# Moving the first norm's work between TensorE, VectorE, ScalarE and GpSimd

**Profiler page.** The page is one execution under the profiler, slowest core; times in us unless marked ns, Lnnn a source line. Parts: engine busy times, 40 slices in busy tenths (PEclk is TensorE's granted clock), DMA queues, the critical chain, the costliest instruction groups (busy, mean ns, idle before and its releaser), DMA issues.

```text
span 3002.7 us, 47236 instructions
## 1 busy us (share of the span) xinstructions
PE 2676.9 (89%) x14033; PEld 2311.5 (77%) x14035; DVE 1838.8 (61%) x3121; ACT 1503.6 (50%) x2613; POOL 868.4 (29%) x615
## 2 busy tenths in 40 slices
PE   3899999999999996899999699749999999999950
PEld 3899888999888885788888588638788888888740
DVE  6688788666677675545441244467866635375858
ACT  5555666666445443434442222226756634375754
POOL 5544555555222211344434111101211111111110
PEclk8999999999999997999999899869999999999985
DMA  6122222000000002444433443428977846486988
GB/s 246 56 63 67 59 58 59 28 25 26 20 18 15 10 11 82 138 132 132 139 113 116 138 168 140 154 102 330 385 284 288 314 147 224 140 314 251 378 318 326
DMA packets 191339, 451.53 MB, mean 150 GB/s; under 512 B 36366, under 2 KB 86582, under 8 KB 189196
## 3 DMA queue, kind: packets, MB, share of 16 engines
q1 hardware_dynamic: 172236, 389.46, 37.1%
q0 software_dynamic: 14400, 52.44, 4.7%
q10 hardware_dynamic: 4608, 8.39, 0.7%
HBM read 380.01 MB, written 70.21 MB: 150 GB/s over the span
## 4 chain that ended last, share of the span: by engine, by line
PE 65%; DVE 11%; issue 9%; DMA 7%; ACT 4%; POOL 2%; DVEq 0%; SPq 0%; ACTq 0%; POOLq 0%
PE bank L2053 13%; PE bank L1833 12%; PE bank L1937 6%; PE bank L1981 4%; DMA sb_w_in<-in_w_gate_up 4%; PE S_ps L2064 3%; PE E_ps L2064 3%; PE O_ps L1903 3%; PE S_ps L1937 3%; PE E_ps L1937 3%; PE S_ps L1886 3%; PE S_ps L1884 2%; PE E_ps L1870 2%; PE S_ps L1981 1%; POOL sb_h_lo L792 1%
## 5 line engine op out<-in xcount | busy, mean ns | idle before, releaser
L792 POOL TENSOR_TENSOR sb_h_lo<-sb_hT,sb_h_hi 128x1024 fp32r<-128x1024 f32 x128 | 339.4, 2652 | 602.8 <-ACT sb_h_hi L926 602.8
L2053 PE MATMUL bank<-sb_gu,sb_x_hiT 128*128 (+1 forms) x1568 | 495.3, 397 | 12.2 <-DVE sb_x_loT L1693 9.5
L1833 PE MATMUL bank<-sb_w_hi,sb_h_hi 128*128 128x384 f32 (+1 forms) x1024 | 403.2, 394 | 11.0 <-POOL sb_h_lo L792 8.8
L2053 PEld LDWEIGHTS bank<-sb_gu,sb_x_hiT 128*128 128x128 f32 x1568 | 294.1, 190 | 75.1 <-issue 11.8
L1833 PE MATMUL bank<-sb_w_hi,sb_h_lo 128*128 128x384 f32 (+1 forms) x1024 | 345.6, 338 | 0.0
L1833 PE MATMUL bank<-sb_w_lo,sb_h_hi 128*128 128x384 f32 (+1 forms) x1024 | 344.9, 337 | 0.0
L1679 DVE TENSOR_TENSOR sb_gu<-sb_w_in,sb_gu 128x1024 f32 (+1 forms) x256 | 301.2, 1221 | 64.8 <-ACT sb_gu L1180 62.9
L1180 ACT ACTIVATE sb_gu<-sb_w_in 128x1024 f32 (+1 forms) x256 | 257.0, 1059 | 109.5 <-DMA sb_w_in<-in_w_gate_up 88.5
L850 POOL TENSOR_TENSOR sb_g_lo<-sb_g_raw,sb_g_hi 128x1408 fp32r<-128x1408 f32 x64 | 212.4, 3339 | 342.0 <-ACT sb_g_hi L1055 342.0
L2053 PE MATMUL bank<-sb_gu,sb_x_loT 128*128 (+1 forms) x784 | 308.2, 393 | 0.0
L1030 ACT ACTIVATE sb_e_sb<-sb_e_sb,sb_o_row 128x256 f32<-128x256 f32 (+1 forms) x320 | 173.7, 545 | 85.1 <-DVE sb_snk L1457 58.3
(11 more groups left out here) (371 smaller groups left out, 6215.0 us busy)
## 6 DMA issues: line engine op xcount, KB each, us to landing
sb_w_in<-in_w_gate_up SPq DMA_DIRECT2D x256, 512.0 KB, 6.4
sb_w_in<-in_w_expert_down SPq DMA_DIRECT2D x128, 512.0 KB, 5.4
sb_g_raw<-in_w_gb SPq DMA_DIRECT2D x64, 704.0 KB, 4.0
sb_late_w<-in_w_ada SPq DMA_DIRECT2D x64, 256.0 KB, 2.9
sb_yp<-y_d SPq DMA_DIRECT2D x16, 1024.0 KB, 6.9
sb_w_raw<-in_w_qkv SPq DMA_DIRECT2D x112, 96.0 KB, 2.0
sb_x_round<-in_x SPq DMA_DIRECT2D x4, 2048.0 KB, 9.4
sb_wada<-in_w_ada SPq DMA_DIRECT2D x8, 1024.0 KB, 5.0
```

What stands on the lines that cost most here:

```text
L792: nc.gpsimd.tensor_tensor(h_lo[c][:], tile_src(g, T), h_hi[c][:].bitcast(F32), ALU.subtract).then_inc(sem("h_lo_ready"), 1)
L1833: last = nc.tensor.matmul(bank[c][:, 0:PASS_COLS].rearrange("p (a m) -> p a m", a=1), x[c][:, k, :], w[:, ds(row + k, 1), :], start=(k == ...
L2053: last = nc.tensor.matmul(PS[j][:].rearrange("p (a n) -> p a n", a=1), x[:, k, :], gu[:, ds(gu_row(e, part, k), 1), j * DE:(j + 1) * DE], ...
```

**Old kernel.**

| what | before |
|---|---|
| median of 3 runs | 3007.15 us |
| the profiled execution's own time | 3004.46 us |
| span of the profiled execution | 3002.7 us |
| TensorE matmul busy | 2676.9 us (89%) |
| VectorE busy | 1838.8 us (61%) |
| ScalarE busy | 1503.6 us (50%) |
| GpSimd busy | 868.4 us (29%) |
| first 85 us: TensorE / VectorE / ScalarE / GpSimd busy | 30.79 / 51.91 / 52.73 / 46.11 us |
| 95 to 520 us: TensorE / VectorE busy | 413.49 / 348.77 us of 425 |

**Task.**

```python
cs = jax.nn.silu(c)                              # (1, 1024)
mod = cs @ w_ada[0] + b_ada[0]                   # (1, 6144), w_ada 1024 x 6144 float32
sh1, sc1, gt1, sh2, sc2, gt2 = jnp.split(mod, 6, axis=-1)
h = rms_norm(x, g_mix) * (1.0 + sc1) + sh1       # x: 2048 tokens x 1024 channels
x = x + gt1 * token_mixer(h, ...)                # projections, banded attention, gates, output
h = rms_norm(x, g_ffn) * (1.0 + sc2) + sh2
x = x + gt2 * hier_moe(h, ...)                   # 32 experts, top 2
out = rms_norm(x, g_final)
```

**Change tried.** Chunks 1 and 3 of the early modulation go to TensorE: `c_sil` is the stationary operand, and eight matmuls of 1 x 512 add up a row in PSUM bank 7, which VectorE copies to SBUF and TensorE turns into columns. VectorE keeps chunks 0 and 2. Bank 7 leaves the transposes, which have six banks in place of seven. The odd rows of each round, which GpSimd scaled (one row alone in the last round), are scaled by VectorE with a broadcast multiply. ScalarE does the squares and scaling of rounds 2 and 3 ahead of the evictions of rounds 0 and 1, and VectorE does its scaling of round 3 ahead of its evictions of round 1. Each late piece is multiplied by a broadcast column and then added, two `tensor_tensor` in place of one `scalar_tensor_tensor`.

```diff
-POOL_ROWS = ((1, 3), (1, 3), (1, 3), (3,))
+DVE_ROWS = (1, 3)
-    TURN_BANKS = 7
+    TURN_BANKS = 6
 # load of the halves of w_ada
-            wait(sp, sem("mod_added"), (KD // 2) * (n - WADA + 1))
+            if n >= WADA:
+                done, count = half_read(n - WADA)
+                sp.wait_ge(sem(done), count)
 # ScalarE
-        take_blocks(0)
         squares(2)
         scale_rows(2)
-        take_blocks(1)
+        take_blocks(0)
         squares(3)
         scale_rows(3)
+        take_blocks(1)
         take_blocks(2)
 # VectorE
+        def take_row(j):
+            dve.wait_ge(sem("mod_rows"), 2 * (j // 2 + 1))
+            wait(dve, sem("mod_mm"), 2 * (j // 2))
+            nc.vector.tensor_copy(mod_row[:], PS[7][0:1, :]).then_inc(sem("mod_row"), 1)
+
+        def scale_rows(q):
+            dve.wait_ge(sem("rstd"), q + 1)
+            for r in DVE_ROWS:
+                row = x_round[q % XBUF][:, r, :]
+                by = rstd1[:, ROUND * q + r:ROUND * q + r + 1].broadcast_to([P, D])
+                nc.vector.tensor_tensor(row, row, by, ALU.mult).then_inc(sem("xn_dve"), 1)
...
         row_stats(0)
+        scale_rows(0)
         dve.wait_ge(sem("c_silu"), 1)
         add_chunk(0)
         row_stats(1)
-        for j in range(1, FIRST_MOD):
-            add_chunk(j)
+        scale_rows(1)
+        take_row(1)
+        add_chunk(2)
+        take_row(3)
         take_columns()
+        row_stats(2)
+        scale_rows(2)
         take_blocks(0)
-        take_blocks(1)
-        row_stats(2)
-        take_blocks(2)
         row_stats(3)
-        take_blocks(3)
+        scale_rows(3)
+        for q in range(1, ROUNDS):
+            take_blocks(q)
 # late_add, VectorE
+            by = by.broadcast_to([P, CHUNK])
             if k == 0:
                 wait(dve, sem("late_mm"), i - 1)
-                ins = nc.vector.tensor_scalar(acc, w, by, None, ALU.mult)
+                nc.vector.tensor_tensor(acc, w, by, ALU.mult).then_inc(sem("late_added"), 1)
             else:
-                ins = nc.vector.scalar_tensor_tensor(acc, w, by, acc, ALU.mult, ALU.add)
-            ins.then_inc(sem("late_added"), 1)
+                link(nc.vector.tensor_tensor(w, w, by, ALU.mult))
+                nc.vector.tensor_tensor(acc, acc, w, ALU.add).then_inc(sem("late_added"), 1)
 # TensorE
+        def mod_chunk(j):
+
+            wait(pe, sem("mod_row"), j // 2)
+            for k in range(KD):
+                n = 2 * j + k // (KD // 2)
+                if k % (KD // 2) == 0:
+                    pe.wait_ge(sem(f"slot_in{n % WADA}"), 16 * (n // WADA + 1))
+                last = nc.tensor.matmul(PS[7][0:1, :], c_sil[:, k:k + 1], wada[n % WADA][:, k % (KD // 2), :], start=(k == 0), stop=(k == KD - 1))
+                if k % (KD // 2) == KD // 2 - 1:
+                    last.then_inc(sem("mod_rows"), 1)
...
+        turn_blocks(0, range(TURN_BANKS))
+        mod_chunk(1)
         mod_columns(0)
-        turn_blocks(0, range(TURN_BANKS))
-        for j in range(1, FIRST_MOD):
-            mod_columns(j)
+        mod_columns(1)
+        mod_chunk(3)
+        mod_columns(2)
+        mod_columns(3)
         turn_blocks(0, range(TURN_BANKS, KD))
```

More of the change, by code:

```diff
@@ L216, in body @@
     mod_sum = [in_lo(f"mod_sum{c}", [P, CHUNK]) for c in range(2)]
+    mod_row = in_lo("mod_row", [1, CHUNK])
     assert in_lo.at <= first_pass_end
@@ L419, in group_of, with half_read @@
         return min(max(T, 0) // TILES_PER_GROUP, 3)
-    TURN_BANKS = 7
+    def half_read(n):
+        j, h = n // 2, n % 2
+        return ("mod_rows", 2 * (j // 2) + h + 1) if j % 2 else ("mod_added", KD * (j // 2) + (KD // 2) * (h + 1))
+    TURN_BANKS = 6
     def turn_bank(n):
-        return PS[(0, 1, 3, 4, 5, 6, 7)[n % TURN_BANKS]][:]
+        return PS[(0, 1, 3, 4, 5, 6)[n % TURN_BANKS]][:]
     def late_piece(T):
@@ L804, in lower_first @@
             nc.gpsimd.tensor_tensor(w_lo[:, rows, :], w_first[:, rows, :], w_hi[:, rows, :].bitcast(F32), ALU.subtract).then_inc(sem("w_lo_ready"), 4)
[L806 to L812, removed]
         pool.wait_ge(sem("turned"), 1)
@@ L815, in _ @@
         nc.gpsimd.tensor_scalar(ang[:], ang[:], lim, -lim, ALU.min, ALU.max).then_inc(sem("reduced"), 1)
-        for q in range(1, ROUNDS):
-            scale_rows(q)
         pool.wait_ge(sem("sumsq"), TT)
@@ L948, in scale_rows @@
             for r in range(ROUND):
-                if r not in POOL_ROWS[q]:
+                if r not in DVE_ROWS:
                     row = x_round[q % XBUF][:, r, :]
@@ L1296, in add_chunk @@
             for k in range(KD):
-                n, m = 2 * j + k // (KD // 2), KD * j + k
+                n, m = 2 * j + k // (KD // 2), KD * (j // 2) + k
                 if k % (KD // 2) == 0:
@@ L1300, in add_chunk @@
                 wait(dve, sem("mod_added"), m)
-                acc, w, by = mod_sum[j % 2][:], wada[n % WADA][:, k % (KD // 2), :], c_sil[:, k:k + 1]
+                acc, w, by = mod_sum[j // 2][:], wada[n % WADA][:, k % (KD // 2), :], c_sil[:, k:k + 1]
                 if k == 0:
-                    wait(dve, sem("mod_mm"), j - 1)
                     ins = nc.vector.tensor_scalar(acc, w, by, None, ALU.mult)
@@ L1789, in _ @@
         pe.wait_ge(sem("c_silu"), 1)
-        def mod_columns(j):
-            pe.wait_ge(sem("mod_added"), KD * (j + 1))
+        def mod_chunk(j):
[7 more added lines that the diff above has]
+                    last.then_inc(sem("mod_rows"), 1)
+        def mod_columns(j):
+            if j % 2:
+                pe.wait_ge(sem("mod_row"), j // 2 + 1)
+                src, by = mod_row, ones_col[0:1, :]
+            else:
+                pe.wait_ge(sem("mod_added"), KD * (j // 2 + 1))
+                src, by = mod_sum[j // 2], ones_col
             for c in range(CHUNK // P):
-                last = nc.tensor.matmul(bank[2][:, 4 * j + c:4 * j + c + 1], mod_sum[j % 2][:, c * P:(c + 1) * P], ones_col, start=True, stop=True)
+                last = nc.tensor.matmul(bank[2][:, 4 * j + c:4 * j + c + 1], src[:, c * P:(c + 1) * P], by, start=True, stop=True)
             last.then_inc(sem("mod_mm"), 1)
         def turn_blocks(q, ks):
-            pe.wait_ge(sem("xn_pool"), sum(len(rows) for rows in POOL_ROWS[:q + 1]))
-            pe.wait_ge(sem("xn_act"), sum(ROUND - len(rows) for rows in POOL_ROWS[:q + 1]))
+            pe.wait_ge(sem("xn_dve"), len(DVE_ROWS) * (q + 1))
+            pe.wait_ge(sem("xn_act"), (ROUND - len(DVE_ROWS)) * (q + 1))
             for k in ks:
```

**Estimate beforehand.** A chain of chunks, evictions and the last load of x was to set the first norm's end; TensorE's 8.1 us of waits bounded the late gain. +3 - 2, about 1 us slower, gave 3008 us, range 3000 to 3015.

**Outcome.** The kernel now needs 1.9% more time.

The changed kernel took 3060.39 us (median of 4 runs, 3057.02 to 3061.44) beside 3003.95 us for the kernel before (4 runs): a ratio of 1.0188, 95% interval 1.0174 to 1.0203, some 56 us slower. Its profiled execution took 3057.02 us, with a span of 3055.2 us, 52.5 us more than the span of before.

A forecast was written before the change was run, and what follows sets the result against it.

The forecast's parts named there:

- The pair: Late pieces, 64 steps: multiply plus add estimated at 1.85 us plus the wait between them, about the fused add's 1882 ns.
- the strongest way to the other side: Plain operations run freely beside GpSimd, the 8.1 us of waits vanish, first norm 2 us ahead: 2997 us; faster: chance 0.15.
- the late term: Late pieces in the 64 steps: TensorE's 8.1 us of waits for VectorE bound the gain; 2 us of it expected.
- The first norm: First norm, up to the first h_lo on GpSimd: 0 to 6 us slower, likeliest 3.
- The reason given: First norm: squares and scaling of round 2 precede round 0's evictions, issuing the last load of x some 5 us later.
- That TensorE's transposes would limit the evictions behind that load: First norm: 24 blocks left to evict behind the last load of x, limited by TensorE's transposes through six banks.

**Why the prediction was wrong.**

The prediction was 3008 us (3000 to 3015), no measurable change; the changed kernel took 3060.39 us.

The main cause is the late piece, the 128 x 512 piece of the modulation's weight that VectorE adds up in each of the first 64 steps of projection and attention: one fused multiply-add became a multiply and an add, and one of the two waited out a long subtraction of GpSimd in each of the 56 pairs, where the fused operation waited in 37 of 56; where both kernels waited alike, the second operation came on top (0.97 us) in a step that the wait had left without slack, 7.60 us in place of 6.60. The split put into the kernel before by itself made it 50 us slower (3054.27 against 3004.03 us). With zeros written in place of GpSimd's subtraction, the kernel with the split took 2988.44 us and the kernel with the fused add 2981.97 us, and by their traces most of that gap of 6.5 us lies in the first norm, 2 us of it in the late stretch.

Point by point:

- **The pair was said to cost about what the fused add costs, 1.85 us against 1.88 us. This step failed.** The pair took 1452 + 2022 ns on average, and the sum had no term for GpSimd's subtraction, beside which the late piece runs. The price had been taken from a plain multiply of 128 x 256 in the rotary (462 ns), and for operations left alone it was, if anything, too high: with the subtraction away, the pair took 0.68 + 0.69 us in a step. But the rotary runs mostly while GpSimd is idle, and the late piece runs just when GpSimd subtracts. The fused add's own mean held the hint: 1.88 us is a mixture of 0.75 us where it starts first and of 2.35 or 3.13 us where the subtraction does. A mean of such cases can't be compared with the time of an operation in another place.
- **Plain operations were thought, in the strongest way to the other side, to run freely beside GpSimd.** They do not. An add that came in while the subtraction ran took 3.25 us and ended 0.56 us behind it. The Trainium skill says in SBUF — State Buffer, under "Who interferes with whom", that a VectorE instruction with two inputs in SBUF contends with a GpSimd instruction that reads SBUF and not with one that only writes it, that the shared ports are an exclusive lock, and that the order of issue decides who blocks. The traces agree: 3.25 us for an add behind a subtraction, 0.68 and 0.69 us across a fill with zeros.
- **The 8.1 us for which TensorE waits on VectorE were taken as the bound of the late term.** Such a row says nothing of the loss, and the wait rose to 39.4 us. It did not bound the gain either: with zeros in place of the subtraction the kernel before came out 22 us faster, though that run shortens GpSimd's work along with VectorE's. A piece grew by 3.47 - 1.88 = 1.59 us and a step by 7.95 - 7.10 = 0.85 us, so that about 0.74 us of slack a step was used up and the rest fell on the end. VectorE's share of busy time in 95 to 520 us, 349 of 425 us before, looked like room; but VectorE's operations of a step stand in one row that leads through the rotary products to TensorE and back. The prediction sought its strongest opposite in a faster kernel, and worked out no slower case for this term.
- **The first norm was to lose 0 to 6 us, likeliest 3. By the times of the whole kernel this held.** In the changed kernel's trace it lost 4.9 us (4 to 10 us by the other traces with it and without it), and with the fused add put back the changed kernel took 3008.04 us, 4 us above before (ratio 1.001, 0.9999 to 1.002). The reason given shows in the trace: the load of the last round of x was issued at 60.5 us instead of 54.4 (5 us later had been estimated), behind evictions that now come after the scaling of round 2. The shift and scale came at 50.6 us, no sooner to speak of, as forecast (51 to 53 us), and the halves of the weight still come through three slots. That TensorE's transposes would limit the evictions behind that load was borne out only in part: of VectorE's twelve evictions there, two waited for TensorE, 0.76 and 0.69 us.

**What to carry to other kernels.**

Where VectorE and GpSimd both read two SBUF operands in each step of a loop, look where each VectorE operation falls beside GpSimd's long one, and not only at their summed time. Here a seam between two of them let GpSimd in, and the later one waited it out (second half); or the first one waited, and the second came on top of a step without slack (first half). Price an operation from rows in the same place of the loop, and look at the shortest and longest time beside the mean before using the mean. A wait that is small today does not bound what can be lost, and here it did not bound the gain; for the loss, look for the slack of the engine that is to get more work.

**What was unexpected of the hardware.**

The two engines did not share: an add that takes 0.69 us across a fill with zeros took 3.25 us behind a subtraction. The subtraction itself hardly suffered: it took 2.99 us behind a 0.68 us multiply, and 2.88 to 2.90 us in the steps after the last late piece. Its time goes with the tiles that it reads: for the first 32 tiles, whose tokens it reads from `hT` one after the other, it took 2.36 to 2.39 us in most steps, and for the next 32, whose tokens it reads four apart, 2.87 us or more. In the second half of the late pieces of the kernel before the fused add alternated between 0.75 and 3.13 us in most steps; that a short add lets the next step begin in the other order is the likely reason, which no run here shows. Taking the subtraction away gave the kernel before 22 us (2981.97 against 3004.03 us), almost three times the 8.1 us for which TensorE was seen to wait for the rotary products. The late stretch went from 397.4 to 378.3 us, 19.1 us of the 22; over its 2368 matmuls TensorE was idle for 11.8 us before and 0.6 us with the zeros, and busy for 385.6 and 377.7 us. So some 8 of the 19 us stood in the trace as longer matmuls and not as waits; why these matmuls took longer stays open.
